# A fused transformer block on one core: the first token tile goes alone, and the second tile's transposes move inside the first projection unit

### What is the reference?

```python
def reference(x, attn_norm_g, w_in, ...):          # x is 1 x 1024 x 1024, float32
    u = rms_norm(x, attn_norm_g)                   # x * rsqrt(mean(x*x) + eps) * g, per row
    proj = u @ w_in                                # 1024 x 1024 times 1024 x 3088
    sq, sk, sv, gq, gk, gv, gr, glr = split_cols(proj, IN_SIZES)
    sb = stick_breaking_attention(rms_norm(sq), rms_norm(sk), sv)      # 8 heads of 64
    go = gla_chunked(gq, gk, gv, log_g(glr))                           # 4 heads, chunks of 64
    h = x + concat(rms_norm(sb), rms_norm(go) * silu(gr)) @ w_out
    return h + hierarchical_moe(rms_norm(h), ...)  # 32 experts, 2 for each token
```

### What was edited?

The queue loads the four first weight quarters ahead of tile 1 of x. ScalarE and VectorE take tile 0 through the scale and the split before they touch tile 1, with the weight splits behind it; from tile 2 on the weave has the order it had. Tile 1 is now scaled with its gain in one VectorE instruction, as tile 0 was, and GpSimd does the gains of tiles 2 to 7. TensorE turns tile 0, begins unit 0, and turns tile 1 after the fifth of the eight steps of unit 0.

```diff
--- before.py
+++ after.py
@@ -376,9 +376,9 @@
 
             load_x(0)
             sp_e.dma_start(gain1[:, :], attn_norm_g[0:1, :].partition_broadcast(P)).then_inc(gain_in, 16)
-            load_x(1)
             for m in range(WIN_RAW):
                 load_win(m)
+            load_x(1)
             for r in range(2):
                 half = slice(SB_DIM * r, SB_DIM * (r + 1))
                 sp_e.dma_start(q_gain[half, :], sb_q_norm_g.rearrange("a d -> d a"),
@@ -556,7 +556,7 @@
 
 
             pool.wait_ge(gain_in, 16)
-            for t in range(1, TILES):
+            for t in range(2, TILES):
                 pool.wait_ge(square_done, t + 1)
                 nc.gpsimd.tensor_tensor(x_in[t][:, :], x_in[t][:, :], gain1[:, :], MUL).then_inc(x_gained, 1)
             pool.wait_ge(square_done, TILES)
@@ -753,7 +753,7 @@
                                                ident[:, :])
                 last.then_inc(u_turned, 1)
 
-            def unit(n):
+            def unit(n, between=None):
 
                 c, t = divmod(n, TILES)
                 tok, width = slice(P * t, P * t + P), WIDTH[GROUPS[c]]
@@ -774,6 +774,8 @@
                                  start=k == 0, stop=k == KT - 1)
                     if t == TILES - 1 and k in (1, 3, 5):
                         last.then_inc(win_used, 1)
+                    if k == 4 and between is not None:
+                        between()
                 last.then_inc(unit_done, 1)
 
             def turn_kq(n):
@@ -812,11 +814,13 @@
 
 
             pe.wait_ge(fixed, 1)
-            for t in range(TILES):
+            turn_u(0)
+            unit(0, between=lambda: turn_u(1))
+            after_unit(0)
+            for t in range(2, TILES):
                 turn_u(t)
-                if t >= 1:
-                    unit(t - 1)
-                    after_unit(t - 1)
+                unit(t - 1)
+                after_unit(t - 1)
             for n in range(TILES - 1, UNITS):
                 unit(n)
                 after_unit(n)
@@ -1265,22 +1269,25 @@
                     act.wait_ge(fill_done, 2 * (b - 1))
                 A(z_h[b % 2][:, :, :], z_raw[b % 2][:, :, :], ACT.Copy).then_inc(z_h_ready, 1)
 
+            def rstd_x(t):
+                act.wait_ge(mean_done, t + 1)
+                rstd_of(row_rstd[:, t:t + 1], row_mean[:, t:t + 1]).then_inc(rstd_done, 1)
+
             square_x(0)
-            for t in range(TILES):
+            rstd_x(0)
+            split_win(0)
+            u_high(0)
+            for m in range(1, 4):
+                split_win(m)
+            square_x(1)
+            rstd_x(1)
+            square_x(2)
+            for t in range(2, TILES):
                 if t + 1 < TILES:
                     square_x(t + 1)
-                act.wait_ge(mean_done, t + 1)
-                rstd_of(row_rstd[:, t:t + 1], row_mean[:, t:t + 1]).then_inc(rstd_done, 1)
-                if t == 0:
-                    split_win(0)
-                    split_win(1)
-                if t:
-                    u_high(t - 1)
-                if t == 1:
-                    split_win(2)
-                    split_win(3)
-                if t >= 2:
-                    drain(t - 2)
+                rstd_x(t)
+                u_high(t - 1)
+                drain(t - 2)
             u_high(TILES - 1)
             for n in range(TILES - 2, UNITS):
                 drain(n)
@@ -1596,31 +1603,36 @@
                     dve.wait_ge(g_exp, t + 1)
                     V.tensor_tensor(k_dec[:, t, :], k_dec[:, t, :], decay[:, :], MUL).then_inc(g_kdec, 1)
 
-            mean_of(0)
-            dve.wait_ge(gain_in, 16)
-            for t in range(TILES):
-                if t + 1 < TILES:
-                    mean_of(t + 1)
+            def u_of(t):
                 dve.wait_ge(rstd_done, t + 1)
                 if t >= 2:
                     dve.wait_ge(u_turned, t - 1)
-                if t == 0:
-                    V.scalar_tensor_tensor(out=u_row[0][:, :], in0=x_in[0][:, :], scalar=row_rstd[:, 0:1], in1=gain1[:, :],
+                    dve.wait_ge(x_gained, t - 1)
+                    V.tensor_scalar(u_row[t % 2][:, :], x_in[t][:, :], row_rstd[:, t:t + 1], None, MUL).then_inc(u_ready, 1)
+                else:
+                    V.scalar_tensor_tensor(out=u_row[t][:, :], in0=x_in[t][:, :], scalar=row_rstd[:, t:t + 1], in1=gain1[:, :],
                                            op0=MUL, op1=MUL).then_inc(u_ready, 1)
-                    win_low(0)
-                    win_low(1)
-                else:
-                    dve.wait_ge(x_gained, t)
-                    V.tensor_scalar(u_row[t % 2][:, :], x_in[t][:, :], row_rstd[:, t:t + 1], None, MUL).then_inc(u_ready, 1)
-                    u_low(t - 1)
-                if t == 1:
-                    win_low(2)
-                    win_low(3)
+
+            mean_of(0)
+            dve.wait_ge(gain_in, 16)
+            u_of(0)
+            win_low(0)
+            u_low(0)
+            for m in range(1, 4):
+                win_low(m)
+            mean_of(1)
+            u_of(1)
+            mean_of(2)
+            for t in range(2, TILES):
+                if t + 1 < TILES:
+                    mean_of(t + 1)
+                u_of(t)
+                u_low(t - 1)
+                if t == 2:
                     dve.wait_ge(kq_gain_in, 64)
                     link(V.tensor_scalar(q_gain[:, :], q_gain[:, :], SB_DIM ** -0.5, None, MUL))
                     V.tensor_tensor(kq_gain[:, :], q_gain[:, :], k_gain[:, :], MUL).then_inc(kq_gain_ready, 1)
-                if t >= 2:
-                    drain(t - 2)
+                drain(t - 2)
             u_low(TILES - 1)
             for n in range(TILES - 2, UNITS):
                 drain(n)
```

### What does the profiler show before the change?

The page is one execution under the profiler, slowest core; times in us unless marked ns, Lnnn a source line. Parts: engine busy times, 40 slices in busy tenths (PEclk is TensorE's granted clock), DMA queues, the critical chain, the costliest instruction groups (busy, mean ns, idle before and its releaser), DMA issues.

```text
span 1256.7 us, 17674 instructions
## 1 busy us (share of the span) xinstructions
PE 1181.4 (94%) x6172; PEld 967.8 (77%) x6172; DVE 871.9 (69%) x991; ACT 734.7 (58%) x894; POOL 273.4 (22%) x250
## 2 busy tenths in 40 slices
PE   4999999999999997999997999999999999999993
PEld 3898777877777775777886888888788778888882
DVE  5821212267656686777779889988888888988880
ACT  4542222266444584222347888887777877788770
POOL 3400000010000002143241233333343222222210
PEclk9999999999999989999988999999999999999997
DMA  8146443020000032365679999999999999999961
GB/s 259 42 147 228 140 166 109 1 66 9 28 9 18 28 141 93 110 240 202 256 274 360 339 375 377 387 366 372 370 386 372 369 380 382 373 382 385 377 241 16
DMA packets 67828, 288.12 MB, mean 229 GB/s; under 512 B 13008, under 2 KB 20193, under 8 KB 43202
## 3 DMA queue, kind: packets, MB, share of 16 engines
q1 hardware_dynamic: 51538, 238.30, 50.0%
q0 software_dynamic: 10864, 30.29, 8.9%
q10 hardware_dynamic: 5376, 18.88, 3.9%
HBM read 242.79 MB, written 48.25 MB: 232 GB/s over the span
## 4 chain that ended last, share of the span: by engine, by line
PE 39%; DMA 11%; DVE 5%; ACT 2%; issue 2%; POOL 0%; ACTq 0%; POOLq 0%; DVEq 0%
PE banks L742 11%; DMA raw<-in_expert_w_up 11%; PE banks L744 11%; PE banks L743 11%; DVE ew_l L1549 2%; ACT ew_h L1377 2%; PE banks L1075 1%; PE banks L983 1%; PE banks L1104 1%; PE banks L907 1%; PE banks L1055 1%; PE banks L920 1%; DVE r_small L1752 1%; PE banks L974 0%; PE banks L1048 0%
## 5 line engine op out<-in xcount | busy, mean ns | idle before, releaser
L1549 DVE TENSOR_TENSOR ew_l<-raw,ew_h 128x2048 fp32r<-128x2048 f32 x192 | 437.9, 2290 | 63.6 <-ACT ew_h L1377 62.9
L1377 ACT ACTIVATE ew_h<-raw 128x2048 fp32r<-128x2048 f32 x192 | 368.3, 1919 | 119.8 <-PE banks L744 55.1
L742 PE MATMUL banks<-ew_h,xb_h 128*128 128x512 f32 x512 | 203.5, 397 | 8.5 <-DVE xb_l L1549 4.3
L744 PE MATMUL banks<-ew_h,xb_l 128*128 128x512 f32 x512 | 200.3, 391 | 0.0
L743 PE MATMUL banks<-ew_l,xb_h 128*128 128x512 f32 x512 | 200.1, 391 | 0.0
L1670 DVE TENSOR_TENSOR_SCAN tails<-tails 128x512 f32<-128x512 f32 (+3 forms) x96 | 94.0, 1021 | 65.8 <-ACT tails L1343 65.7
L742 PE MATMUL banks<-win_h,u_h 128*128 128x512 f32 (+1 forms) x320 | 122.4, 382 | 0.1
L742 PEld LDWEIGHTS banks<-ew_h,xb_h 128*128 128x128 f32 x512 | 96.9, 189 | 30.6 <-issue 11.1
L744 PE MATMUL banks<-win_h,u_l 128*128 128x512 f32 (+1 forms) x320 | 118.8, 371 | 0.0
L743 PE MATMUL banks<-win_l,u_h 128*128 128x512 f32 (+1 forms) x320 | 118.7, 371 | 0.0
L744 PEld LDWEIGHTS banks<-ew_h,xb_l 128*128 128x128 f32 x512 | 96.5, 189 | 20.6
(11 more groups left out here) (242 smaller groups left out, 2002.0 us busy)
## 6 DMA issues: line engine op xcount, KB each, us to landing
raw<-in_expert_w_gate SPq DMA_DIRECT2D x64, 1024.0 KB, 12.2
raw<-in_expert_w_up SPq DMA_DIRECT2D x64, 1024.0 KB, 13.5
raw<-in_expert_w_down SPq DMA_DIRECT2D x64, 1024.0 KB, 12.6
rows_dram<-zero_rows ACTq DMA_DIRECT2D x8, 2048.0 KB, 7.7
win_raw<-in_w_in SPq DMA_DIRECT2D x16, 512.0 KB, 5.4
x_in<-in_x SPq DMA_DIRECT2D x8, 512.0 KB, 9.9
raw<-in_w_out SPq DMA_DIRECT2D x4, 1024.0 KB, 5.0
h_row<-in_x SPq DMA_DIRECT2D x8, 512.0 KB, 6.7
```

Of the source, the lines that this page charges most:

```text
L742: mm(ps, lh, rh, start=start, stop=False)
L744: return mm(ps, ll, rh, start=False, stop=stop)
L1377: A(ew_h[slot % SPLIT][:, :], raw[raw_slot][:, :], ACT.Copy).then_inc(ew_h_ready, 1)
L1549: return V.tensor_tensor(dst, src, high.bitcast(fp32), SUB)
```

### How long did it take before?

| what | before |
|---|---|
| median of 3 runs | 1257.7 us (1253.04 to 1259.57) |
| the profiled execution | 1258.56 us, span 1256.7 us |
| TensorE busy | 1181.4 us, 94% of the span |
| VectorE busy | 871.9 us, 69% |
| ScalarE busy | 734.7 us, 58% |
| TensorE busy from 0 to 12.7 us | 0.00 us |
| TensorE busy from 12.7 to 21.9 us | 3.54 us |
| TensorE busy from 48.5 to 70 us | 21.38 us |

### Faster or slower?

Faster: a run takes 0.57% less time than it did.

The changed kernel took 1249.99 us (median of 4 runs, 1249.4 to 1251.59) against 1258.3 us for the kernel before (4 runs): a ratio of 0.9943 with a 95% interval of 0.9923 to 0.9963. Run again later beside the kernel before, it took 1251.15 us against 1257.51 us, a ratio of 0.9964 (0.9944 to 0.9985). The quotients of the medians, 0.9934 and 0.9949, lie inside the same intervals. The kernel is faster by about half a per cent.

A forecast was written before the change was run, and what follows sets the result against it. The prediction took the opening, where TensorE has almost nothing to do, as the limit: its saving shifts all that follows. Unit 1 starting 29.8 - 22.5 = 7.3 us earlier, kept to the end, gave 1250.4 us, between 1245 and 1257 us.

The forecast's parts named there:

- The forecast's likeliest case: Whole kernel: faster by over 0.5%, chance 0.57; within 0.5% had 0.35, slower by over 0.5% had 0.08.
- Two waits make the opening long: Opening: tile 0's scale waits for tile 1's square, unit 0 for tile 1's scaling and transposes; removal saves about 10 us.
- Most of the 10 us is lost again: Opening: unit 0 starts about 10 us earlier, but unit 1 needs tile 2, landing at 16.13 us, and gains 7.3 us.
- The sum for unit 1's start: Opening: 16.1 + 1.2 + 2.3 + 0.8 + 1.3 + 0.8 = 22.5 us, so unit 1 starts 7.3 us earlier than 29.8 us.
- the scaling of tile 2: Term of unit 1's sum: about 0.8 us of scaling, after the squares and GpSimd's gain of 2.34 us.
- The other terms: In unit 1's sum: two squares of 1.2 us, GpSimd's gain of 2.34 us, tile 1's low half 1.3 us on VectorE.
- the slack: Last term of unit 1's sum: called one us in words, entered as 0.8 us.
- TensorE keeps what the opening gives: After the opening: projections, bound by TensorE at 6.8 us a unit, keep the 7.3 us; later stages shift too.
- The expert stage as the way to a slower kernel: Expert stage: some 17 more rounds through weight transfers would cost back 12 us, giving 1262 us.
- the price that the forecast used: Expert stage: a round through weight transfers takes 18.48 us, against 17.75 us where TensorE sets it.

### Why was the prediction right in its time, and where a step of it failed?

The main cause of the outcome is the shorter opening: the projections' steady order begins 5.4 us earlier (transposes of tile 3 at 30.40 us instead of 35.76 us, and at 30.04 us instead of 35.44 us in a second pair of profiles). By itself that is a ratio of 1 - 5.4/1257.7 = 0.9957, inside the intervals of both comparisons, 0.9943 (0.9923 to 0.9963) and 0.9964 (0.9944 to 0.9985). The measured 1249.99 us lie 0.4 us from the forecast 1250.4 us, but that closeness is in part luck. The forecast's likeliest case, faster by over 0.5 per cent, is not settled either: the opening alone is worth 0.43 per cent, and both intervals reach to either side of 0.5.

- **Two waits make the opening long, and the change removes both: right.** Tile 0's scale no longer waits for tile 1, and unit 0 starts at 12.40 us instead of 21.93 us (forecast 11.7 us). With TensorE alone set back to turning tile 1 ahead of unit 0, the opening ended at 32.53 us: the place of the transposes gives 2.1 us of the 5.4 us, and the rest of the change, with the new order on ScalarE and VectorE, 3.2 us.
- **Most of the 10 us is lost again, because unit 1's place depends on tile 2: right.** Tile 2 is squared as it lands, at 16.50 us (16.13 us before), and unit 1 follows from it. With tile 1 loaded ahead of the weights again the opening ended at 30.46 us.
- **The sum for unit 1's start, from tile 2's arrival to tile 1's low half, 22.5 us: too small.** Unit 1 started at 24.41 us, so the shift was 5.4 us and not 7.3 us. The term that was mis-sized is the scaling of tile 2, forecast at 0.8 us. It took 2.72 us, from 20.34 to 23.06 us, since GpSimd had gone on to the gain of tile 3, which lasted to 22.52 us. With that gain held until tile 2 was scaled, the scaling took 0.75 us and the opening ended at 28.64 us. The other terms nearly cancelled: tile 2 was squared 0.4 us later than forecast and its gain was done later too, while of the slack, 0.8 us in the sum (called one us beside it), only 0.14 us was used. The trace of the kernel before had the sign: its scaling of tile 1 took 2.61 us beside a gain on GpSimd, that of tile 2 0.74 us once the gain was over, and those of tiles 3 to 5 again 2.66 us or more. The Trainium skill, in SBUF — State Buffer, "Who interferes with whom", says that a VectorE instruction in a two-port mode contends with GpSimd for a shared pair of ports, and that the one that issues first has the pair for its whole length while the other is blocked. No trace here shows the mode, but the trace agrees with such a wait: the scaling ended 0.54 us after the gain, a little less than the 0.75 us that it takes alone.
- **TensorE keeps what the opening gives: right.** The next stretch, 306 us of projections and first attention, took 305.99 us before and 306.06 us after (306.00 and 307.58 us in the second pair, but up to the weight split behind it the changed kernel was still 6.5 us ahead). The check from the other side holds too: with only tile 1's load moved behind the weights, the opening grew by 3.7 us and the kernel was slower, 1261.41 us at a ratio of 1.0032 (1.0015 to 1.005). In each of the variants the shift of the opening alone gives a ratio inside the interval of its times: 0.9958 with tile 1 loaded ahead of the weights again, 0.9974 with tile 1 turned ahead of unit 0, 0.9943 with the gain of tile 3 held, 1.0029 with nothing but the load moved.
- **The expert stage as the way to a slower kernel: it did not happen, and its price was wrong.** More rounds did go through the weight transfers, 13 instead of 9, at 18.26 us each against 17.75 us where TensorE sets them. But the stage took 564.29 us instead of 564.61 us. The excess over 17.75 us adds up to 6.7 us now and to 6.5 us before (9 rounds of 18.48 us), so one more round of that kind does not cost a fixed 0.73 us, the price that the forecast used.
- **The rest.** The first two profiles are 9.0 us apart, 3.6 us more than the openings. Of this, 1.64 us come from the last part of the kernel, and are granted clock that wanders: the kernel before took 27.28 us there in one profile and 25.67 us in another. What caused the other 2 us stays open. In this pair the 3.6 us more than made up for the 1.9 us by which the sum fell short. The time forecast was thus met with an opening smaller than forecast and with stretches behind it that no step of the forecast had.

### What carries over to other kernels?

When an order is woven one tile ahead, the first tile pays for it: look whether the very first step waits for the second tile's data, and peel that tile off, with the consumer's first work put into the wait for the next. Change the engines' order first: here the order of the loads was worth nothing that shows once the engines had theirs, and made the kernel slower without it. Before you enter a VectorE duration into a sum, see what GpSimd does at that moment in the new order, as the same scaling took 0.75 us or 2.72 us.

### What did the runs show of the hardware that I had not expected?

In one profile a VectorE instruction on one element per partition took over a microsecond beside GpSimd: the product of the two 128x1 gains took 0.16 us in the changed kernel and 1.17 us with tile 3's gain held, ending at 23.35 us with GpSimd's instruction (20.93 + 2.40 = 23.33 us). The 128x1 scaling just ahead of it, with one input from SBUF and a constant, took 0.14 us though GpSimd was busy then too.

TensorE's clock differs between executions of one program. In the last expert block, behind the same idle time of 2.24 us, matmuls took 0.63 us for a stretch of 3 us in one profile of the kernel before, at a granted clock of 0.50, and about 0.39 us throughout in the other, at 1.00. These are the engine's two levels, 1.2 and 2.4 GHz. Two profiles of one kernel differed by up to 1.6 us in a stretch for it (27.28 and 25.67 us), which is not small beside the 5.4 us that this change gives.
